# Row sums of four-head maps moved from ScalarE to VectorE, and four tiles per layer accumulated in 256 columns of PSUM

## The chip, the cores and the metric

The kernel runs on one core of a Trainium2 chip. The metric is the device time of one execution in microseconds, as the median of several runs. Times inside an execution come from the hardware profiler.

## The reference

A float32 network of two blocks over 256 tokens of 1024 channels, each block two layers deep. A layer of the first block normalizes, projects with `w_in`, and runs two attentions side by side: a windowed one with sinks (A), and one with three branches (B: compressed, selected, window). What matters here is the masked softmax, which needs the sum over keys of every row:

```
p = exp(scores - m)
p = p / (sum(p, axis=-1) + exp(sink - m))        # attention A
p = p / max(sum(p, axis=-1), TINY)               # the branches of B
```

The attentions' outputs go through `w_branch_a` and `w_branch_b`, are gated with sigmoids of further columns of `h @ w_in`, and go through `w_out`; a convolutional feed-forward part follows. The second block (stick-breaking attention, two SwiGLU parts) is not touched by the change.

## The kernel before, in words

Every engine runs an instruction order that is written out by hand, and the engines wait for each other with semaphores. Each weight is split into a high and a low part (`whi`, `wlo`), each activation too (`hsA`, `hsB`: 256 columns of high part, then 256 of low part). A dense tile (`tile`, lines 1537 and 1540) takes for each step k of the contraction two matmuls into one PSUM bank:

```
high:  out_[:, 0:512]   += whi[k] x (high | low part of the activation)
lower: out_[:, 256:512] += wlo[k] x (high part)
```

The tile is the sum of the two halves of the bank. ScalarE copies the second half into the buffer `low` (`low_copy`), and VectorE adds the first half to it (`tile_sum`, line 967).

The first block's attention is a loop over 18 maps per layer: `MAPS` lists six maps of attention A (branch 0), then for each of six units the selected and the window branch. A unit is either four heads of the first 128 queries with 128 keys each, or two heads of the second 128 queries with 256 keys each; a map always has 128 rows of 512 scores. Maps 0, 3, 6, 7, 12 and 13 have four heads. Step i of the loop holds, on each engine, in this order:

- TensorE: scores of map i (line 1806); a tile of the fourth early gate at i = 1 and 3, the compressed branch's scores at i = 2; transposes of the probabilities of map i - 4 (line 1825), at i = 4 also those of the compressed branch (line 1831); the product with V of map i - 5 (line 1855, with line 1851 for the compressed branch). The first two products wait for `tile_out`, `fourth + 2`: until VectorE has summed both tiles of the fourth gate, which lie in the banks that the products write.
- VectorE: mask, scale and maximum of map i (line 1215), the sink's term (line 1220), then for map i - 1 the wait for `exp_ready`, the sum's last step (line 1232 with sinks, 1230 without) and the reciprocal (line 1233). At i = 2 and 4 it sums the fourth gate's tiles into `tm`; at i = 2 and 3 it works on the compressed branch (lines 1184 to 1199). Two parts of a weight split stand at i = 0 and 1.
- ScalarE: the high part of an attention output, the copy `PT` of transposed probabilities of map i - 4, then the exponentials of map i, one per head, each with `accum_out`, which yields the row sum with an instruction of its own. At i = 1 and 3 it makes the half copies of the fourth gate's tiles.
- GpSimd: scales the probabilities of map i by reciprocal and gate (line 1451).

At the end of the loop TensorE runs two tiles of the first mixing chunk (`fill`, `fill + 1`), four steps each, between the last products with V; ScalarE and VectorE sum them.

`seq.link(...)` on an engine lets the next instruction wait until the linked one has written its result.

Of the kernel before, what the change touches and what calls it, by code (L numbers as in the profile page):

```python
# [10 lines left out]
ALU = mybir.AluOpType  # L11
# [4 lines left out]
P = 128  # L16
# [175 lines left out]
def build(nc, a, out):  # L192
# [208 lines left out]
    PLACED = {p["early"][3][1] + m: 2 + m for p in PLAN.one for m in range(2)}  # L401
    PLACED.update({p["fill"] + m: 4 + m for p in PLAN.one for m in range(2)})

    def mix_order(x):

        return [(0, 0), (1, 0), (0, 1), (1, 1)] if x == 0 else [(0, 0), (0, 1), (1, 0), (1, 1)]
# [180 lines left out]
    def _(act):  # L587
# [22 lines left out]

        def low_copy(t, n=S, scale=1.0):

            act.wait_ge(sum_ready, t + 1)
            if t in EXTRA:
                act.wait_ge(tile_out, t - 3)
            f(low[:, t % 4, 0:n], tile_bank(t)[:, n:2 * n], ACT.Copy, scale=scale).then_inc(low_ready, 1)
# [92 lines left out]
        for L, p in enumerate(PLAN.one):  # L709
# [61 lines left out]
            done = len(MAPS) * L  # L771
            for i in range(len(MAPS) + SKEW + 3):
                m = i - SKEW - 2
                if m == len(MAPS) - 1:
                    low_copy(p["fill"])
                if m in LAST_MAP:
                    o = LAST_MAP.index(m)
                    act.wait_ge(pv_done, done + m + 1)
                    dst, src = o_places(o)
                    f(dst(0), src, ACT.Copy).then_inc(o_hi, 1)  # L780
                m = i - SKEW
                if m == len(MAPS) + 1:
                    low_copy(p["fill"] + 1)
                    split_to(p["early"][3][0] + 3)
                if 0 <= m < len(MAPS):
                    act.wait_ge(pt_ready, done + m + 1)
                    if m >= 2:
                        act.wait_ge(pv_done, done + m - 1)
                    f(PT[:, m % 2, :], bank[6 + m % 2][:, :], ACT.Copy).then_inc(pt_out, 1)
                if m == 0:  # L790
                    act.wait_ge(cmp_t, L + 1)
                    f(PCT, bank[7][:, 0:S], ACT.Copy).then_inc(cmp_t_out, 1)
                if i < len(MAPS):
                    u, br = MAPS[i]
                    nh = len(UNITS[u][2])
                    keys = 512 // nh
                    s_ = st[:, i % RINGP]
                    act.wait_ge(nmax_ready, done + i + 1)
                    if br == 0:
                        f(s_[:, 2, 0:nh], s_[:, 2, 0:nh], ACT.Exp)  # L800
                    for x in range(nh):
                        p_ = PB[:, i % RINGP, x * keys:(x + 1) * keys]
                        ins = f(p_, p_, ACT.Exp, bias=s_[:, 0, x:x + 1], scale=-1.0, accum_out=s_[:, 1, x:x + 1])
                    ins.then_inc(exp_ready, 1)
                if i in (1, 3):
                    low_copy(fourth + i // 2)
                if i == 2:
                    act.wait_ge(cmp_x, L + 1)
                    f(PC[:, :, :, 0:N_CMP], PC[:, :, :, 0:N_CMP], ACT.Exp, scale=SCALE).then_inc(cmp_e, 1)
                if m == len(MAPS) - 1:  # L810
                    split_to(p["early"][3][0] + 3, 0)
# [135 lines left out]
    def _(dve):  # L947
# [14 lines left out]
        def tile_sum(t, dst, n=S, scale=1.0):  # L962

            b = t % 4
            dve.wait_ge(low_ready, t + 1)
            if scale == 1.0:
                v.tensor_tensor(dst, tile_bank(t)[:, 0:n], low[:, b, 0:n], ALU.add).then_inc(tile_out, 1)  # L967
            else:
                v.scalar_tensor_tensor(dst, tile_bank(t)[:, 0:n], scale, low[:, b, 0:n], ALU.mult, ALU.add).then_inc(tile_out, 1)  # L969
# [131 lines left out]
        for L, p in enumerate(PLAN.one):  # L1101
# [32 lines left out]
            for c in range(13):  # L1134
# [9 lines left out]
                elif c in (9, 11):  # L1144
                    j = (c - 9) // 2
                    for n in range(2):
                        tile_sum(p["early"][j][1] + n, gate_place(j)[:, n, :])
                elif c > 8:
                    n, t = c // 2 - 5, p["cmp"][c // 2 - 5][1]
                    dve.wait_ge(low_ready, t + 1)  # L1150
                    dve.wait_ge(cmp_clear, 2 * L + 2)
                    r = slice(0, 4 * N_CMP)
                    v.tensor_tensor(HE[r, n, :], tile_bank(t)[r, 0:P], low[r, t % 4, 0:P], ALU.add).then_inc(tile_out, 1)
                    split_to(c0 + c + 3)
# [48 lines left out]
            for i in range(len(MAPS) + SKEW + 3):  # L1203
# [19 lines left out]
                if 0 <= m < len(MAPS):  # L1223
# [2 lines left out]
                    nh = len(hs)  # L1226
                    s_ = st[:, m % RINGP]
                    dve.wait_ge(exp_ready, done + m + 1)
                    if br:
                        seq.link(v.tensor_scalar(s_[:, 1, 0:nh], s_[:, 1, 0:nh], TINY, None, ALU.max))  # L1230
                    else:
# [288 lines left out]
    def _(pe):  # L1520
# [7 lines left out]
        def tile(t, c, ks, beside=None, n=S):  # L1528
# [5 lines left out]
            for x, (at, rhs) in enumerate(ks):  # L1534

                def high():
                    return mm(out_[:, 0:2 * n], whi[slot][:, at:at + P], rhs[:, 0:2 * n], start=x == 0, stop=False, **g32)  # L1537

                def lower():
                    return mm(out_[:, n:2 * n], wlo[slot][:, at:at + P], rhs[:, 0:n], start=False, stop=False, **g32)  # L1540
                if x % 2:
                    lower()
# [460 lines left out]
```

## Time and profile before

| | us |
|---|---|
| median of 3 runs | 1699.01 (1698.98 to 1699.31) |
| span of the profiled execution, first to last instruction | 1697.7 |
| TensorE busy | 1681.8 (99%) |
| VectorE busy | 1217.0 (72%) |
| ScalarE busy | 1030.9 (61%) |
| GpSimd busy | 694.6 (41%) |

Of the profiled execution's own time only the span is given; the median of the runs is 1.3 us above it. Busy shares are means over the whole span; the attention of the two layers of the first block takes from about 87 to 134 us and from about 459 to 506 us. The granted TensorE clock was full in all of the 40 slices of the page.

### The profile page before, as it was taken

What the parts mean: (1) busy time and instruction counts of PE and PEld (TensorE: products, weight loads), DVE (VectorE), ACT (ScalarE), POOL (GpSimd) and SP (SyncE); (2) the same over time, 40 slices, a digit from 0 to 9 for tenths busy, and PEclk for the clock granted to TensorE, in tenths of its full rate; (3) what the DMA queues carried; (4) which work ended last, traced back from release to release, by engine and by line L of the source; (5) the groups of instructions that cost most, each with busy time, mean ns of one, the idle gap of its engine ahead of it and who ended that gap; (6) DMA issues with size and microseconds to landing.
All of it is one profiled execution on the core that took longest, in us unless ns stands there. A gap on an engine that the chain in (4) does not pass through costs nothing.

```text
span 1697.7 us, 26081 instructions
## 1 busy us (share of the span) xinstructions
PE 1681.8 (99%) x9714; PEld 1441.0 (85%) x9714; DVE 1217.0 (72%) x1832; ACT 1030.9 (61%) x1933; POOL 694.6 (41%) x672
## 2 busy tenths in 40 slices
PE   8999999999999999999999999999999999999998
PEld 7868888889868988889888978888898888788887
DVE  7977799958868799957664757665576647576663
ACT  5687666645786766655553657554565536575543
POOL 4154166602046176506660052673066600517640
PEclk9999999999999999999999999999999999999999
DMA  8925486576807676649656636866496665357662
GB/s 242 240 72 159 135 234 192 174 223 174 208 20 207 162 204 185 214 146 248 188 185 223 202 96 155 227 177 217 142 244 182 190 227 190 108 143 218 186 211 75
DMA packets 416352, 306.70 MB, mean 181 GB/s; under 512 B 10179, under 2 KB 369013, under 8 KB 416226
## 3 DMA queue, kind: packets, MB, share of 16 engines
q1 hardware_dynamic: 415536, 304.51, 61.7%
q8 instruction: 77, 1.26, 0.3%
q0 software_dynamic: 688, 0.53, 0.1%
q14 instruction: 49, 0.40, 0.1%
q10 hardware_dynamic: 2, 0.00, 0.0%
HBM read 303.95 MB, written 1.05 MB: 180 GB/s over the span
## 4 chain that ended last, share of the span: by engine, by line
PE 92%; DVE 4%; ACT 1%; DMA 1%; POOL 1%; issue 1%; SPq 0%; DVEq 0%; POOLq 0%
PE bank L1537 33%; PE bank L1540 16%; PE bank L1651 9%; PE bank L1652 9%; PE bank L1653 9%; PE bank L1603 3%; PE bank L1614 3%; PE bank L1611 3%; DVE whl L959 1%; DMA raw<-in_w_in 1%; PE bank L1584 1%; PE bank L1855 1%; PE bank L1825 1%; DVE PB L1215 1%; PE bank L1573 1%; PE bank L1575 1%
## 5 line engine op out<-in xcount | busy, mean ns | idle before, releaser
L959 DVE TENSOR_TENSOR whl<-raw,whl 128x1024 fp32r<-128x1024 f32 (+2 forms) x572 | 738.8, 1315 | 171.7 <-ACT whl L593 167.1
L1537 PE MATMUL bank<-hsA,whl 128*128 128x512 f32 x2384 | 762.9, 397 | 0.7 <-DVE U L969 0.6
L593 ACT ACTIVATE whl<-raw 128x1024 fp32r<-128x1024 f32 (+2 forms) x572 | 575.4, 1029 | 161.6 <-PE bank L1653 103.9
L1540 PEld LDWEIGHTS bank<-hsA,whl 128*128 128x128 f32 x2384 | 447.9, 188 | 101.4
L1540 PE MATMUL bank<-hsA,whl 128*128 128x256 f32 x2384 | 473.0, 278 | 0.0
L1537 PEld LDWEIGHTS bank<-hsA,whl 128*128 128x128 f32 x2384 | 369.3, 189 | 6.0 <-issue 3.2
L593 ACT ACTIVATE low<-bank 128x256 f32<-128x256 f32 x390 | 145.6, 379 | 274.9 <-PE bank L1537 255.3
L1402 POOL TENSOR_TENSOR HB<-CB,UB 128x256 f32<-128x256 f32 x88 | 123.7, 1405 | 337.9 <-ACT CB L596 337.2
L1651 PE MATMUL bank<-whl,hid 128*128 128x512 f32 x528 | 205.9, 390 | 0.0
L1653 PE MATMUL bank<-whl,hid 128*128 128x512 f32 x528 | 205.4, 389 | 0.0
L1652 PE MATMUL bank<-whl,hid 128*128 128x512 f32 x528 | 205.4, 389 | 0.0
L967 DVE TENSOR_TENSOR UB<-bank,low 128x256 f32<-128x256 f32 x264 | 108.8, 416 | 111.3 <-ACT low L593 111.2
L1403 POOL TENSOR_TENSOR hid<-CB,UB 128x256 fp32r<-128x256 f32 x88 | 145.0, 1648 | 0.0
L1402 POOL TENSOR_TENSOR HB<-CB 128x256 f32<-128x256 f32 x44 | 63.2, 1436 | 139.0 <-ACT CB L596 139.0
L1653 PEld LDWEIGHTS bank<-whl,hid 128*128 128x128 f32 x528 | 99.1, 188 | 20.6
L1652 PEld LDWEIGHTS bank<-whl,hid 128*128 128x128 f32 x528 | 99.1, 188 | 20.4
L1651 PEld LDWEIGHTS bank<-whl,hid 128*128 128x128 f32 x528 | 99.1, 188 | 20.3
L1298 DVE SCALAR_TENSOR_TENSOR CB<-UB,convT,CB 128x256 f32<-128x256 f32 x176 | 114.0, 706 | 0.0
L1404 POOL TENSOR_TENSOR hid<-HB,hid 128x256 fp32r<-128x256 f32 x132 | 109.6, 830 | 10.3
L1614 PE MATMUL bank<-hsA,whl 128*128 128x256 f32 x448 | 92.7, 285 | 0.5 <-DVE whl L959 0.5
L1611 PE MATMUL bank<-hsA,whl 128*128 128x256 f32 x448 | 90.5, 283 | 0.0
L1478 POOL MEMSET CU<- 128x4 f32 x2 | 0.2, 103 | 192.1 <-DVE U L967 192.1
(227 smaller groups left out, 2033.1 us busy)
## 6 DMA issues: line engine op xcount, KB each, us to landing
raw<-in_ffn_w_up SPq DMA_DIRECT2D x176, 512.0 KB, 5.3
raw<-in_ffn_w_down SPq DMA_DIRECT2D x120, 512.0 KB, 4.6
raw<-in_w_in SPq DMA_DIRECT2D x96, 512.0 KB, 6.3
raw<-in_ffn_w_gate SPq DMA_DIRECT2D x88, 512.0 KB, 4.1
raw<-in_w_out SPq DMA_DIRECT2D x32, 512.0 KB, 4.7
raw<-in_ffn_w_down SPq DMA_DIRECT2D x24, 256.0 KB, 3.0
G<-in_norm_g SPq DMA_DIRECT2D x12, 512.0 KB, 8.1
raw<-in_cmp_w SPq DMA_DIRECT2D x8, 512.0 KB, 5.9
```

Of the source, the lines that this page charges most:

```text
L593: return nc.scalar.activation(out_, in_, func, **kw)
L959: v.tensor_tensor(wlo[c_ % RING][:, x:y], raw[:, c_ % RAW, x:y], whi[c_ % RING][:, x:y].bitcast(F32), ALU.subtract)\
L1298: ins = v.scalar_tensor_tensor(y[:, n, :], UB[:, j % 2, n, k:S + k], convT[:, k, at:at + 1], y[:, n, :], ALU.mult, ALU.add)
L1402: g_.tensor_tensor(HB[:, j % 2, :], x, y, ALU.mult)
L1403: seq.link(g_.tensor_tensor(dst[:, 0:S], x, y, ALU.mult))
L1537: return mm(out_[:, 0:2 * n], whi[slot][:, at:at + P], rhs[:, 0:2 * n], start=x == 0, stop=False, **g32)
L1540: return mm(out_[:, n:2 * n], wlo[slot][:, at:at + P], rhs[:, 0:n], start=False, stop=False, **g32)
L1611: return mm(out_, whi[c % RING][:, at(m, k):at(m, k) + P], both(k, 1), start=False, stop=j == 0 and k == KD - 1, **g32)
L1614: return mm(tile_bank(t + m)[:, S:2 * S], wlo[c % RING][:, at(m, k):at(m, k) + P], hsA[:, k, 0:S], start=False, stop=j > 0 and k == KD - 1 ...
L1651: mm(y, hi, whi[s][:, x * HALF:x * HALF + HALF], start=k == k_first, stop=False, **g32)
L1652: mm(y, lo, whi[s][:, x * HALF:x * HALF + HALF], start=False, stop=False, **g32)
L1653: ins = mm(y, hi, wlo[s][:, x * HALF:x * HALF + HALF], start=False, stop=k == k_end, **g32)
```

## The change

In the six four-head maps of each layer ScalarE's exponentials no longer accumulate; VectorE sums the 4 x 128 probabilities of each row with one `tensor_reduce`, linked, ahead of line 1232 or 1230. Four tiles per layer (`ALONE`: both of the fourth early gate, and `fill`, `fill + 1`) are accumulated in the first 256 columns of their bank: the 512-column matmul becomes two of 256 columns with the same weights, and the third goes to the same columns. ScalarE makes no half copy of these tiles; VectorE waits for TensorE and copies the bank. Since ScalarE's count of half copies skips them, the other sums wait for a count that `low_at` corrects.

```diff
+    ALONE = {p[k] + m for p in PLAN.one for k in ("fill",) for m in range(2)} | {p["early"][3][1] + m for p in PLAN.one for m in range(2)}
+
+    def low_at(t):
+
+        return t + 1 - sum(a <= t for a in ALONE)
...
                 m = i - SKEW - 2
-                if m == len(MAPS) - 1:
-                    low_copy(p["fill"])
...
                 if m == len(MAPS) + 1:
-                    low_copy(p["fill"] + 1)
                     split_to(p["early"][3][0] + 3)
...
                     for x in range(nh):
                         p_ = PB[:, i % RINGP, x * keys:(x + 1) * keys]
-                        ins = f(p_, p_, ACT.Exp, bias=s_[:, 0, x:x + 1], scale=-1.0, accum_out=s_[:, 1, x:x + 1])
+                        if nh == 4:
+                            ins = f(p_, p_, ACT.Exp, bias=s_[:, 0, x:x + 1], scale=-1.0)
+                        else:
+                            ins = f(p_, p_, ACT.Exp, bias=s_[:, 0, x:x + 1], scale=-1.0, accum_out=s_[:, 1, x:x + 1])
                     ins.then_inc(exp_ready, 1)
-                if i in (1, 3):
-                    low_copy(fourth + i // 2)
...
         def tile_sum(t, dst, n=S, scale=1.0):
             b = t % 4
-            dve.wait_ge(low_ready, t + 1)
+            if t in ALONE:
+                dve.wait_ge(sum_ready, t + 1)
+                v.tensor_copy(dst, tile_bank(t)[:, 0:n]).then_inc(tile_out, 1)
+                return
+            dve.wait_ge(low_ready, low_at(t))
...
                     dve.wait_ge(exp_ready, done + m + 1)
+                    if nh == 4:
+                        seq.link(v.tensor_reduce(s_[:, 1, :], PB[:, m % RINGP, :].rearrange("p (h k) -> p h k", h=4), AX_X, ALU.add))
                     if br:
...
                 def high():
+                    if t in ALONE:
+                        mm(out_[:, 0:n], whi[slot][:, at:at + P], rhs[:, 0:n], start=x == 0, stop=False, **g32)
+                        return mm(out_[:, 0:n], whi[slot][:, at:at + P], rhs[:, n:2 * n], start=False, stop=False, **g32)
                     return mm(out_[:, 0:2 * n], whi[slot][:, at:at + P], rhs[:, 0:2 * n], start=x == 0, stop=False, **g32)
                 def lower():
+                    if t in ALONE:
+                        return mm(out_[:, 0:n], wlo[slot][:, at:at + P], rhs[:, 0:n], start=False, stop=False, **g32)
                     return mm(out_[:, n:2 * n], wlo[slot][:, at:at + P], rhs[:, 0:n], start=False, stop=False, **g32)
```

## Rows read from the trace of the kernel before

**Rows 1.** The page, busy time and share of the span, instructions of each engine.
```profile
PE 1681.8 (99%) x9714; PEld 1441.0 (85%) x9714; DVE 1217.0 (72%) x1832; ACT 1030.9 (61%) x1933; POOL 694.6 (41%) x672
```

**Rows 2.** Busy time by stretch: length, then PE, PEld, DVE, ACT, POOL (instructions), clock, DMA.
```profile
98.00:104.00 6.00, 5.30 (x46) 3.24 (x44) 5.64 (x31) 5.80 (x24) 3.30 (x8) 1.00 0.00 0
110.00:116.00 6.00, 6.00 (x59) 3.99 (x58) 4.04 (x27) 5.90 (x22) 4.08 (x8) 1.00 0.00 0
131.94:171.94 40.00, 40.00 (x236) 34.81 (x235) 33.04 (x43) 29.42 (x60) 19.59 (x18) 1.00 0.63 184
```

**Rows 3.** Timeline of TensorE, first layer: start, duration, line, count [idle before, releaser].
```profile
99.60 0.44 PE L1831 MATMUL bank<-const,U 128*128 128x128 f32 x2 [0.70 <-DVE U L1199]
...
100.66 0.63 PE L1825 MATMUL bank<-const,PB 128*128 128x128 f32 x4
101.29 0.65 PE L1855 MATMUL bank<-PT,V 128*64 128x256 f32 x4
...
102.52 0.66 PE L1825 MATMUL bank<-const,PB 128*128 128x128 f32 x4
103.10 0.66 PE L1855 MATMUL bank<-PT,V 128*64 128x128 f32 x8
...
108.78 0.66 PE L1855 MATMUL bank<-PT,V 128*64 128x128 f32 x8 [0.18 <-ACT PT L593]
...
110.00 0.66 PE L1825 MATMUL bank<-const,PB 128*128 128x128 f32 x4
```

**Rows 4.** Timeline of VectorE, first layer.
```profile
91.69 0.16 DVE L1220 TENSOR_TENSOR st<-st,sink 128x2 f32<-128x2 f32 x1
91.77 0.15 DVE L1232 TENSOR_TENSOR st<-st 128x4 f32<-128x4 f32 x1
...
95.39 0.41 DVE L1187 TENSOR_REDUCE stc<-U 128x16 f32<-128x240 f32 x1
95.83 0.17 DVE L1188 TENSOR_SCALAR stc<-stc 128x16 f32<-128x16 f32 x1
...
100.75 0.40 DVE L967 TENSOR_TENSOR tm<-bank,low 128x256 f32<-128x256 f32 x1
```

**Rows 5.** VectorE's groups by form: out<-in, shapes, count, busy us, mean ns.
```profile
L1169 DVE TENSOR_TENSOR VC<-bank,const 128x512 f32<-128x512 f32 x2 | 1.4, 692 | 0.0
L1093 DVE COPY convT<-bank 128x88 f32<-128x88 f32 x3 | 0.5, 233 | 0.0
L1095 DVE COPY posT<-bank 128x128 f32<-128x128 f32 x1 | 0.3, 275 | 0.0
```

**Rows 6.** Timeline of ScalarE, first layer.
```profile
102.38 0.20 ACT L596 ACTIVATE st<-st 128x2 f32<-128x2 f32 x1
...
104.51 0.20 ACT L596 ACTIVATION_READ_ACCUMULATOR PB<-PB,st 128x1 f32 x1
104.60 0.39 ACT L596 ACTIVATE PB<-PB,st 128x128 f32<-128x128 f32 x1
...
108.09 0.59 ACT L593 ACTIVATE PT<-bank 128x512 f32<-128x512 f32 x1
```

**Rows 7.** Timeline of TensorE: a run of 256-column matmuls, and a dense tile.
```profile
209.32 0.28 PE L1614 MATMUL bank<-hsA,whl 128*128 128x256 f32 x1
209.44 0.28 PE L1611 MATMUL bank<-hsA,whl 128*128 128x256 f32 x1
...
222.24 0.62 PE L1537 MATMUL bank<-hsA,whl 128*128 128x512 f32 x2
...
222.93 0.63 PE L1537 MATMUL bank<-hsA,whl 128*128 128x512 f32 x2
```

**Rows 8.** Timeline of TensorE, second layer.
```profile
471.02 0.44 PE L1831 MATMUL bank<-const,U 128*128 128x128 f32 x2 [0.69 <-DVE U L1199]
```

**Rows 9.** Line 1112 on VectorE: duration ns minimum/median/maximum, first and last start.
```profile
L1112 DVE TENSOR_TENSOR U<-cq,tm x14: 425/606/877, 30.7 to 445.1; 128x256 f32<-128x256 f32 x14
```

**Rows 10.** Timeline of GpSimd, first layer.
```profile
106.38 1.74 POOL L1451 TENSOR_SCALAR PB<-PB,st,gates 128x128 f32<-128x128 f32 x4 [1.39 <-DVE st L1233]
```

More of the change, by code:

```diff
@@ L611, in low_copy @@
         def low_copy(t, n=S, scale=1.0):
+            assert t not in ALONE
             act.wait_ge(sum_ready, t + 1)
@@ L1149, in _ @@
                     n, t = c // 2 - 5, p["cmp"][c // 2 - 5][1]
-                    dve.wait_ge(low_ready, t + 1)
+                    dve.wait_ge(low_ready, low_at(t))
                     dve.wait_ge(cmp_clear, 2 * L + 2)
```

## The prediction

> **What bounds the kernel now.** I read the page first, then the busy time by stretches, then the timelines of the stretch that the change touches, engine by engine. The page says that TensorE is busy for 99% of the span [rows 1]; all its idle time is some 16 us, so a change can give a lot back only by taking TensorE work away, and this one takes none. The stretches say where TensorE's holes are in the first layer's attention: 0.70 us are missing from 98 to 104 us, nothing from 110 to 116, and nothing in the 40 us behind the attention [rows 2]. The timeline of TensorE names the holes: it waits 0.70 us for VectorE's compressed-branch probabilities (line 1199) at 99.60, and 0.18 us for ScalarE's copy of transposed probabilities at 108.78 [rows 3]. The second layer repeats this 371.4 us later, with 0.69 us at 471.02 [rows 8].
>
> Who ends last in that stretch is VectorE. From 98 to 104 us it is busy for 5.64 of 6 us [rows 2], and the rest of the time is the short gap behind its linked instructions; its timeline shows no wait for another engine in those 6 us. So whatever is added to VectorE's order there arrives at everything behind it. A second place matters as much, although no wait is booked on it: the first product with V (line 1855) at 101.29 may start only when VectorE has emptied both banks of the fourth gate tile. The second of these sums starts at 100.75 and takes 0.40 us [rows 4], so it ends at 101.15, and the product starts 0.14 us later. Transposes normally hand over after 0.58 us (102.52 to 103.10); here it took 0.63 (100.66 to 101.29) [rows 3]. The product was therefore already held, by some 0.05 us, by this sum.
>
> **VectorE: the reductions.** Per layer six maps have four heads: maps 0, 3, 6, 7, 12 and 13. For each, VectorE now adds up 128x512 before it can go on. The trace has the same operation on 240 elements: 0.41 us, and the linked instruction behind it starts 0.44 us after it [rows 4]. It has no reduction of 512; an elementwise operation on 512 elements took 0.692 us [rows 5]. Per element that is (0.692 - 0.41) / (512 - 240) = 1.04 ns, one element at a time, so I take 0.69 + 0.03 for the link = 0.72 us. It stands where the sink sum starts now, 0.08 us behind line 1220 [rows 4], and pushes all that follows by its full length. Bounds: 0.44 us from below, were 512 elements as quick as the 240; from above 0.72 x 606/425 = 1.03 us, if it is stretched as the median addition of line 1112 is against the shortest one [rows 9].
>
> The Trainium skill ("VectorE: DVE Perf Modes", the TRN2 errata section) gives 58 cycles plus one per element for operands in SBUF; by that the reduction would be an estimated 0.59 us and the whole sum below 0.4 us less. The 240-element row does not fit it (it gives 0.31, the trace has 0.41), so the measurement decides.
>
> **VectorE: the tile copies.** Four additions per layer become copies from PSUM. The trace has copies of 88 columns (233 ns) and 128 columns (275 ns) [rows 5]: 1.05 ns a column, so 256 columns take 275 + 128 x 1.05 = 410 ns, against 400 for the addition. Nothing is saved; half the length (0.2 us) would be the bound below. Nor does the earlier release help: VectorE was not waiting for ScalarE's half copy at the two fourth-gate sums, and at the two filler sums (from 132 us on) TensorE has no hole that an earlier copy could fill [rows 2].
>
> **ScalarE.** It loses two half copies ahead of the first probabilities, two after the attention, and four accumulator reads per four-head map. A read holds up the next exponential by about 0.09 us (104.51 to 104.60) [rows 6], so at least 0.36 us go per map. ScalarE is not what ends last once VectorE is later, except at 108.78, which is settled below.
>
> **TensorE.** A filler matmul of 512 columns becomes two of 256 with one more weight load: 8 steps for each of two gate tiles, 4 for each of two filler tiles, 24 per layer. In a run of 256-column matmuls, each with its own weights, one starts every 0.12 us; a step of 512 + 256 takes 0.69/2 = 0.345 us [rows 7]. Three of 256 give 0.36, so 0.015 us a step. The 16 steps of the gate tiles lie ahead of the wait at 99.60 and are hidden by it; if that cover were gone they would cost 0.24 us. The 8 steps of the fillers are exposed: 0.12 us at most, I take 0.05 us per layer.
>
> **The sum.** Reading the first layer's order forward:
> The reduction of map 0 comes ahead of line 1199, so the wait at 99.60 lasts to 100.32, and TensorE is 0.72 us late. The reduction of map 3 comes ahead of the second fourth-gate copy: it starts 2 x 0.72 = 1.44 us later and ends at 100.75 + 1.44 + 0.41 = 102.60; the first product with V starts at 102.74 instead of 101.29, so TensorE is 1.45 us late, half of it by a second stall which the trace of before does not have.
> ScalarE gets map 5's maximum 1.45 us late (it took it at 102.38 [rows 6]), sheds eight accumulator reads (maps 6 and 7, 0.72 us) before it ends the copy which began at 108.09, and is there 0.73 us late. TensorE, 1.45 us late, no longer waits for it, so the 0.18 us are absorbed: 1.45 - 0.18 = 1.27 us.
> The reductions of maps 6, 7, 12 and 13 are hidden. VectorE is busy for 4.04 of 6 us there [rows 2], a step of TensorE lasts about 1.8 us, and a map's transposes come four steps after its scores. For the tightest, map 6: GpSimd ended it at 106.38 + 1.74 = 108.12 [rows 10] and its transposes began at 110.00 [rows 3], 1.88 us of slack; its reduction moves GpSimd by 1.45 + 0.72 at worst, TensorE by 1.27, which leaves some 1.0 us. If that cover were gone, each would cost up to 0.72 us.
> Behind the attention TensorE runs without a hole, so nothing is given back: 1.27 + 0.05 = 1.32 us per layer, 2.6 us for two. The profiled execution has a span of 1697.7 us, which becomes 1700.3; the runs' median lies 1.3 us above that span (1699.01), and I put the same there: **1701.6 us**.
>
> **Rivals.**
> *The second stall doesn't bind.* If the product with V can start after the first delay alone, TensorE is 0.72 - 0.18 = 0.54 us late per layer, about 1.2 us in all with the fillers: 1700.2. Against it: the 0.63 us above, and no idle time on VectorE to soften it. A reduction of the lower bound gives nearly the same: 2 x 0.44 - 0.18 = 0.70 us per layer, 1700.5.
> *ScalarE's relief is what counts.* If the reductions cost nothing on the path, the most to be had is the two holes, 0.88 us per layer, 1.8 us: 1697.2. Against it: VectorE's 5.64 of 6 us. Even this is too small to be told from no change (0.2%, 3.4 us, is about what a measurement of this kernel can tell).
> *The reductions are stretched by GpSimd, slower.* Line 1112 takes 425 ns at its shortest and 606 at its median [rows 9], while GpSimd multiplies next to it. GpSimd scales probabilities while map 3 is reduced. With 1.03 us each, a layer loses 2 x 1.03 - 0.18 + 0.05 = 1.93 us, 3.9 in all: 1702.9. It decides from 2d - 0.13 = 1.7, that is d = 0.92 us per reduction. Against it: line 1112 reads two tensors in SBUF and a reduction reads one; but no row shows a reduction beside GpSimd for its whole length, so the rival keeps a fair chance.
> The Trainium skill ("GPSIMD Engine Reference", Specifications) says that GpSimd contends with VectorE instructions that have two SBUF inputs or run in a two-port mode. By that rule a reduction with its one input would not be stretched and the rival would fall; no run here shows it.
>
> **How the numbers follow.** Forecast as summed 0.62, the smaller loss (no second stall or a quicker reduction) 0.15, the stretched reductions or a like loss on VectorE 0.17, ScalarE's relief 0.06. The stretch ends above 3.4 us; the forecast and the smaller loss within it; half of the relief's chance I leave for a gain beyond what the holes show. So faster 0.03, same 0.80, slower 0.17. The range goes from just below the smaller losses, 1700.0, to just above the stretched case, 1703.2; it leaves out the relief and some of the upper tail.
>
> **What would show it.** After: six reductions of about 0.69 us per layer on VectorE, no accumulator reads for 128x128 exponentials; TensorE's wait for line 1199 about 1.4 us instead of 0.70; a new wait of about 0.7 us at the first product with V, for VectorE's copy; the wait of 0.18 us gone; three 256-column matmuls in about 0.35 us. The prediction is wrong if the reductions are much shorter or longer than 0.7 us, if the new wait is missing, or if TensorE shows holes after map 6.

## The result, and the profile after

| | before | after |
|---|---|---|
| median of 20 runs, us | 1698.72 (1698.2 to 1700.55) | 1702.7 (1701.06 to 1706.58) |
| span of the profiled execution, us | 1697.7 | 1701.5 |

The ratio is 1.0024, with a 95% interval of 1.0017 to 1.003: the change makes the kernel 4.0 us slower. The forecast was 2.6 us slower, 1701.6 us, and its range, 1700.0 to 1703.2, holds the time. The time was forecast 1.1 us too low and the loss 1.4 us too small; the two differ because the forecast started from the median of three runs, 0.3 us above that of twenty. The loss lies a little over the bound of 0.2% that the prediction set between same and slower, and the interval holds that bound.

The page of after (busy time and share of each engine, to be read against [rows 1]) shows the exchange: ScalarE is busy for 5 us less, VectorE for 5.5 us more, TensorE as long as before.

```profile
PE 1681.9 (99%) x9762; PEld 1443.4 (85%) x9762; DVE 1222.5 (72%) x1844; ACT 1025.7 (60%) x1877; POOL 693.2 (41%) x672
```

The waits of TensorE in the attention after, both layers together (what waited, for whom: us in total, times, the longest); before they were 1.4 us in two for line 1199 and 0.4 in two for ScalarE's `PT` [rows 3, 8].

```profile
PE bank L1847 <- DVE U L1208: 2.6, 2, 1.3
PE bank L1871 <- DVE tm L972: 1.5, 2, 0.8
PE bank L1871 <- DVE hsB L1260: 0.4, 2, 0.2
```

The first two are the longer wait and the new wait that the prediction named. The third was not foreseen: the product with V waits for line 1260, VectorE's low part of the attention's heads (line 1249 before).

The timeline of TensorE after, first layer, against [rows 3]. Line 1841 is the transposes, line 1871 the product with V, line 1549 the first filler tile:

```profile
101.00 0.44 PE L1847 MATMUL bank<-const,U 128*128 128x128 f32 x2 [1.26 <-DVE U L1208]
...
103.41 0.65 PE L1871 MATMUL bank<-PT,V 128*64 128x256 f32 x4 [0.75 <-DVE tm L972]
...
108.27 0.66 PE L1841 MATMUL bank<-const,PB 128*128 128x128 f32 x4
109.06 0.65 PE L1871 MATMUL bank<-PT,V 128*64 128x256 f32 x4
110.28 0.66 PE L1841 MATMUL bank<-const,PB 128*128 128x128 f32 x4
111.14 0.66 PE L1871 MATMUL bank<-PT,V 128*64 128x128 f32 x8 [0.20 <-DVE hsB L1260]
...
132.63 0.39 PE L1549 MATMUL bank<-hsB,whl 128*128 128x256 f32 x1
```

The same places before, the transposes and the fourth product, and the first filler tile:

```profile
106.14 0.66 PE L1825 MATMUL bank<-const,PB 128*128 128x128 f32 x4
106.73 0.65 PE L1855 MATMUL bank<-PT,V 128*64 128x256 f32 x4
...
130.27 0.50 PE L1537 MATMUL bank<-hsB,whl 128*128 128x512 f32 x1
```

The wait of 0.75 us stands at 103.41, where it was forecast. The wait of 0.18 us for ScalarE's `PT` is gone, but at the same product (111.14) there is one of 0.20 for `hsB`. The product before it, at 109.06, shows no idle time, yet it starts 0.79 us behind its transposes instead of 0.58 or 0.59: it is held too, behind the modelled end of the transposes.

The timeline of VectorE after, against [rows 4]. Line 1178 opens the attention, line 1239 is the new reduction, line 972 the copy of a gate tile, line 1260 the low part of the heads:

```profile
88.44 0.69 DVE L1178 TENSOR_TENSOR VC<-bank,const 128x512 f32<-128x512 f32 x1
...
92.46 0.68 DVE L1239 TENSOR_REDUCE st<-PB 128x4 f32<-128x512 f32 x1
93.18 0.16 DVE L1243 TENSOR_TENSOR st<-st 128x4 f32<-128x4 f32 x1
...
102.87 0.39 DVE L972 COPY tm<-bank 128x256 f32<-128x256 f32 x1
...
107.64 0.69 DVE L1239 TENSOR_REDUCE st<-PB 128x4 f32<-128x512 f32 x1
...
108.66 0.26 DVE L1260 TENSOR_TENSOR hsB<-bank,hsB 128x128 fp32r<-128x128 f32 x1
...
109.52 0.68 DVE L1239 TENSOR_REDUCE st<-PB 128x4 f32<-128x512 f32 x1
...
110.73 0.26 DVE L1260 TENSOR_TENSOR hsB<-bank,hsB 128x128 fp32r<-128x128 f32 x1
```

From the reduction's start to the next instruction it is 0.72 us (92.46 to 93.18), as forecast. The last four rows show the unforeseen wait being made: each low part now stands behind a reduction, ends at 108.66 + 0.26 = 108.92 and 110.99, and the products start at 109.06 and 111.14, about 0.15 us after. The timeline of VectorE before has the `VC` addition, then line 1230 (the sum's last step for map 6, where a reduction now starts) and the same two low parts:

```profile
87.74 0.69 DVE L1169 TENSOR_TENSOR VC<-bank,const 128x512 f32<-128x512 f32 x1
...
105.89 0.17 DVE L1230 TENSOR_SCALAR st<-st 128x4 f32<-128x4 f32 x1 [0.51 <-ACT PB L596]
...
106.19 0.26 DVE L1249 TENSOR_TENSOR hsB<-bank,hsB 128x128 fp32r<-128x128 f32 x1
...
108.37 0.26 DVE L1249 TENSOR_TENSOR hsB<-bank,hsB 128x128 fp32r<-128x128 f32 x1
```

Before, the first of the low parts starts 0.30 us behind that step (105.89 to 106.19); after, it starts 1.02 us behind the reduction's start (107.64 to 108.66).

To measure the stage itself, I take the time from the start of the `VC` addition (line 1169 before, 1178 after) to the first filler matmul, in the same execution: 44.19 us after (132.63 - 88.44) and 42.53 before (130.27 - 87.74). In the second layer it is 44.23 and 42.52. The products with V, counted from the same start, show where the 1.66 and 1.71 us arise:

| product with V, us from the `VC` addition's start | 1st | 2nd | 3rd | 4th | 5th | 6th |
|---|---|---|---|---|---|---|
| before, layer 1 | 13.55 | 15.36 | 17.18 | 18.99 | 21.04 | 22.85 |
| after, layer 1 | 14.97 | 16.78 | 18.61 | 20.62 | 22.70 | 24.51 |
| difference | +1.42 | +1.42 | +1.43 | +1.63 | +1.66 | +1.66 |

All of it has arisen by the fifth product, and nothing is added or given back after. The reductions of maps 12 and 13, which come later, cost nothing.

### The profile page after: what moved, and what is told of

It is laid out like the page before. It is cut to its first block, busy times and chain, and to the rows that moved or that the text cites. A ratio compares the mean times of both kernels' runs of the same rounds, so it can differ in the third digit from the quotient of the medians.

```text
span 1701.5 us, 26133 instructions
## 1 busy us (share of the span) xinstructions
PE 1681.9 (99%) x9762; PEld 1443.4 (85%) x9762; DVE 1222.5 (72%) x1844; ACT 1025.7 (60%) x1877; POOL 693.2 (41%) x672
## 4 chain that ended last, share of the span: by engine, by line
PE 91%; DVE 5%; DMA 1%; POOL 1%; ACT 1%; issue 1%; SPq 0%; DVEq 0%; POOLq 0%
PE bank L1551 32%; PE bank L1556 16%; PE bank L1667 9%; PE bank L1668 9%; PE bank L1669 9%; PE bank L1619 3%; PE bank L1630 3%; PE bank L1627 3%; DVE whl L964 1%; DMA raw<-in_w_in 1%; PE bank L1600 1%; PE bank L1871 1%; PE bank L1841 1%; DVE PB L1224 1%; PE bank L1589 1%
## 5 line engine op out<-in xcount | busy, mean ns | idle before, releaser
L1551 PE MATMUL bank<-hsA,whl 128*128 128x512 f32 x2352 | 751.6, 397 | 0.0
L1556 PEld LDWEIGHTS bank<-hsA,whl 128*128 128x128 f32 x2352 | 441.9, 188 | 100.1
L1556 PE MATMUL bank<-hsA,whl 128*128 128x256 f32 x2352 | 466.6, 278 | 0.0
L1551 PEld LDWEIGHTS bank<-hsA,whl 128*128 128x128 f32 x2352 | 364.1, 189 | 4.1 <-issue 2.3
L599 ACT ACTIVATE low<-bank 128x256 f32<-128x256 f32 (+1 forms) x382 | 142.9, 379 | 279.2 <-PE bank L1551 259.8
L1630 PE MATMUL bank<-hsA,whl 128*128 128x256 f32 x448 | 92.6, 284 | 0.5 <-DVE whl L964 0.5
L1627 PE MATMUL bank<-hsA,whl 128*128 128x256 f32 x448 | 90.5, 283 | 0.0
```

Of the source, the lines that this page charges most:

```text
L599: return nc.scalar.activation(out_, in_, func, **kw)
L1627: return mm(out_, whi[c % RING][:, at(m, k):at(m, k) + P], both(k, 1), start=False, stop=j == 0 and k == KD - 1, **g32)
L1630: return mm(tile_bank(t + m)[:, S:2 * S], wlo[c % RING][:, at(m, k):at(m, k) + P], hsA[:, k, 0:S], start=False, stop=j > 0 and k == KD - 1 ...
```

## The experiments

The theory after the result was: the reductions lengthen VectorE's order, and that order holds TensorE at three kinds of place (line 1208's probabilities, the gate tiles' banks, the banks that the heads' low part frees). The rivals: the tiles are what costs; the late reductions are hidden as forecast, and the rest of the loss lies elsewhere; TensorE or a reduction itself is slower. Stage lengths are as above, for layers 1 and 2, from the profiled execution; the ratio is against the kernel before on the same chip. The medians are of eleven runs, of six for e2 and five for e11.

| kernel | median us, before beside it | ratio (95%) | stage, layer 1 and 2 |
|---|---|---|---|
| e1_tiles_only | 1698.53, 1698.79 | 0.9999 (0.999 to 1.0008) | 42.52, 42.53 |
| e2_sums_only | 1704.06, 1698.79 | 1.0033 (1.0022 to 1.0045) | 46.60, 46.60 |
| e3_late_sums | 1699.24, 1698.79 | 1.0001 (0.9992 to 1.001) | 42.77, 42.78 |
| e4_first_sums | 1701.78, 1698.79 | 1.0021 (1.0012 to 1.003) | 43.97, 43.96 |
| e5_heads_first | 1702.63, 1698.96 | 1.0024 (1.0015 to 1.0033) | 45.16, 43.91 |
| e6_copy_first | 1702.43, 1698.96 | 1.0022 (1.0013 to 1.003) | 44.21, 44.19 |
| e7_after_late_split | 1699.52, 1698.96 | 1.0005 (0.9996 to 1.0014) | 42.99, 42.80 |
| e8_before_late_split | 1697.87, 1698.96 | 0.9993 (0.9984 to 1.0002) | 41.94, 41.96 |
| e9_heads_copy_first | 1701.77, 1698.75 | 1.0017 (1.0008 to 1.0026) | 43.89, 43.91 |
| e10_all_orders | 1698.88, 1698.75 | 0.9999 (0.999 to 1.0008) | 42.67, 42.66 |
| e11_sums_twice | 1708.88, 1698.75 | 1.0059 (1.0047 to 1.0072) | 47.22, 46.92 |
| e12_best | 1697.77, 1698.75 | 0.9994 (0.9985 to 1.0003) | 41.97, 41.98 |

**The tiles alone (e1_tiles_only).** The exponentials accumulate again and VectorE makes no reduction; the four tiles stay as changed.

```diff
-                        if nh == 4:
+                        if False:
...
-                    if nh == 4:
+                    if False:
```

> The four 256-column tiles per layer alone; the exponentials keep their accumulators and VectorE makes no reductions. If the loss comes from VectorE's order (theory A: two reductions ahead of the compressed branch's probabilities and of the second fourth-gate copy, and two more ahead of the low parts of the heads), the tiles are nearly free: 0 to +0.3 us against the kernel before, and TensorE waits 0.7 us for the compressed probabilities as before. If the extra weight loads and the narrower matmuls slow TensorE (theory B), it keeps 2 us or more of the 4.

The stage is as long as before. The timeline of TensorE in this kernel shows the gate tiles' longer steps inside the first wait, which is 0.54 us instead of the 0.70 of [rows 3]:

```profile
99.94 0.44 PE L1847 MATMUL bank<-const,U 128*128 128x128 f32 x2 [0.54 <-DVE U L1208]
```

So 0.16 us of longer gate tiles are hidden (0.24 was the prediction's sum), and ScalarE's saved copies give nothing. The filler tiles lie behind the stage's end: from the first of their matmuls to the first one that takes `hsA` it is 6.54 us here and in the kernel after, 6.48 before, 0.06 us per layer. The tiles are not what costs.

**The reductions alone (e2_sums_only).** The tiles as before, ScalarE's half copies with them.

```diff
-    ALONE = {p[k] + m for p in PLAN.one for k in ("fill",) for m in range(2)} | {p["early"][3][1] + m for p in PLAN.one for m in range(2)}
+    ALONE = set()
...
+                if m == len(MAPS) - 1:
+                    low_copy(p["fill"])
...
+                    low_copy(p["fill"] + 1)
...
+                if i in (1, 3):
+                    low_copy(fourth + i // 2)
```

> The reductions alone, with 512-column tiles and ScalarE's half copies as before. Theory A: +3.2 to +4 us against the kernel before, with a wait of 1.3 to 1.4 us for the compressed probabilities, one of about 0.7 us at the first product with V, and a first filler tile that starts about 1.6 us late in each layer. Theory B: +2 us or less.

The waits are those of the kernel after, 1.42 and 0.76 us (the first is longer by the 0.16 us of e1). But the stage lasts 2.4 us longer still, in both layers. Busy time by stretches of 2 us in this execution (columns as in [rows 2]: the granted clock is the third from last) shows why:

```profile
102.00:104.00 2.00, 1.24 (x10) 0.74 (x8) 1.93 (x7) 1.67 (x6) 0.93 (x3) 0.78 0.00 0
104.00:106.00 2.00, 2.00 (x14) 1.29 (x11) 0.94 (x8) 1.45 (x6) 1.43 (x4) 0.50 0.00 0
...
110.00:112.00 2.00, 2.00 (x19) 1.27 (x20) 1.79 (x9) 1.96 (x7) 0.93 (x3) 1.00 0.00 0
```

At the second wait TensorE's granted clock falls from 1.00 to 0.50, from 2.4 to 1.2 GHz, and is back from about 110 us. In the profiled execution of the kernel after it stayed at 1.00. The median lies 1.3 us above the upper end of what was expected. In the one run of this kernel with a mean clock of 1.000 (the granted clock averaged over the whole run) the time is 1701.55 us, like the kernel after in its own runs at 1.000.

**Late and first reductions apart (e3_late_sums, e4_first_sums).** VectorE sums only maps 6, 7, 12 and 13 in the one, only maps 0 and 3 in the other; the rest accumulate on ScalarE. The tiles stay as changed.

```diff
-                        if nh == 4:
+                        if i in (6, 7, 12, 13):
...
-                    if nh == 4:
+                    if m in (6, 7, 12, 13):
```

> The change, but maps 0 and 3 keep their accumulators; VectorE reduces only maps 6, 7, 12 and 13. Theory A: the wait for the compressed probabilities is 0.7 us and the one at the first product with V is gone, but the reductions of maps 6 and 7 make the low parts of the heads late, and the products with V of maps 3 and 4 wait for them: 0.2 to 0.4 us a layer, +0.4 to +0.9 us in all with the fillers. The prediction took these four reductions as hidden; by that the time would be 0.3 us below the kernel before.

> The change, but only maps 0 and 3 are reduced; the other four-head maps keep their accumulators. Theory A: 1.45 us a layer at the first product with V as in the change; ScalarE sheds nothing in maps 6 and 7, so its wait of 0.18 us at the product of map 4 stays: +2.9 to +3.2 us in all, that is, most of the loss. If the later four reductions carried the loss, it would be below +1.5 us.

The late ones cost 0.24 to 0.26 us per layer, the first ones 1.44. Together that is 1.68 to 1.70, the 1.66 and 1.71 of the kernel after. TensorE's timelines, first of e3, then of e4:

```profile
107.51 0.65 PE L1871 MATMUL bank<-PT,V 128*64 128x256 f32 x4 [0.15 <-DVE hsB L1260]
109.59 0.66 PE L1871 MATMUL bank<-PT,V 128*64 128x128 f32 x8 [0.21 <-DVE hsB L1260]
```

```profile
103.06 0.65 PE L1871 MATMUL bank<-PT,V 128*64 128x256 f32 x4 [0.75 <-DVE tm L972]
110.56 0.66 PE L1871 MATMUL bank<-PT,V 128*64 128x128 f32 x8 [0.18 <-ACT PT L599]
```

Without the first reductions only the two `hsB` waits are left; without the late ones these are gone and the old wait for `PT` is back, since ScalarE keeps the accumulator reads of maps 6 and 7. So the late reductions are not all hidden, and which waits they make is shown.

**The low part ahead of the reduction (e5_heads_first).** At the four steps where a late reduction stands, VectorE makes the low part of the heads first; `heads(m)` is the removed lines as a function.

```diff
+                if i in (7, 8, 13, 14):
+                    heads(i - SKEW - 2)
...
-                m = i - SKEW - 2
...
-                if m in LAST_MAP:
-                    o = LAST_MAP.index(m)
-                    dve.wait_ge(o_hi, 12 * L + o + 1)
-                    dst, src = o_places(o)
-                    v.tensor_tensor(dst(1), src, dst(0).bitcast(F32), ALU.subtract).then_inc(o_done, 1)
+                if i not in (7, 8, 13, 14):
+                    heads(i - SKEW - 2)
```

> The change, with VectorE making the low part of a head (line 1260 of the change) ahead of the reduction in the steps that reduce maps 6, 7, 12 and 13. If those two reductions cost time only by making the low parts late, the products with V of maps 3 and 4 no longer wait, and each layer gets back about 0.4 us: 0.8 us below the change, some +2.6 to +2.9 us against the kernel before where the clock is not reduced, which is the sum of the prediction. If the lateness there has another cause (ScalarE or GpSimd), it stays at the change's time.

In the second layer the fifth product starts 22.25 us behind the `VC` addition, against 21.03 before and 22.74 after: +1.22, which is the first product's +1.47 less the 0.25 us that the old `PT` wait had cost that step. The prediction had 1.27. The stage there is 0.32 us shorter than in the kernel after (43.91 against 44.23). The sixth product then loses 0.17 us again (24.23 - 22.84 = +1.39): see e9. In the first layer the clock fell in this execution, and the stage took 45.16 us, 1.25 more than in the second (busy time by stretches, columns as above):

```profile
102.00:104.00 2.00, 1.25 (x8) 0.37 (x6) 1.90 (x10) 1.15 (x6) 1.41 (x4) 0.68 0.00 0
104.00:106.00 2.00, 2.00 (x13) 1.60 (x12) 0.97 (x9) 1.45 (x6) 0.93 (x2) 0.50 0.04 8
```

Over all its runs the kernel is no faster than the kernel after: the expected 0.8 us is not seen in the median (1702.63), and nine of its eleven runs have a mean clock below 1.000.

**The second gate copy ahead of map 3's reduction (e6_copy_first).**

```diff
+                if i == 4:
+                    tile_sum(fourth + 1, gate_place(3)[:, 1, :])
...
-                if i in (2, 4):
+                if i == 2:
```

> The change, with the second fourth-gate copy ahead of the reduction of map 3, nothing else. The wait of 0.75 us at the first product with V goes. If the loss were the sum of single waits, 1.4 us would come back. By the theory of one VectorE order that is too long, nothing comes back: the order up to the low part of the second head is as long as before, and the product of map 3 waits for it instead, about 1.65 us late a layer, +3.2 to +3.5 us in all; less only as far as the clock falls more rarely.

The 0.75 us at the first product are gone, and nothing is won. TensorE's timeline in e6:

```profile
99.63 0.44 PE L1849 MATMUL bank<-const,U 128*128 128x128 f32 x2 [1.29 <-DVE U L1208]
105.17 0.66 PE L1873 MATMUL bank<-PT,V 128*64 128x128 f32 x8 [0.25 <-ACT PT L599]
107.67 0.65 PE L1873 MATMUL bank<-PT,V 128*64 128x256 f32 x4 [0.63 <-DVE hsB L1262]
109.74 0.66 PE L1873 MATMUL bank<-PT,V 128*64 128x128 f32 x8 [0.20 <-DVE hsB L1262]
```

The first product is early, 14.19 us behind the `VC` addition instead of 14.97; the third then waits 0.25 us for ScalarE's `PT`, and the fourth is held by VectorE, at 107.67 - 87.03 = 20.64 us, where it was at 20.62 in the kernel after. That place is set by VectorE's order up to it, which is as long as it was; which wait comes first on the way makes no difference.

**Both orders at once (e9_heads_copy_first),** the edits of e5 and e6 together.

```diff
+                if i in (7, 8, 13, 14):
+                    heads(i - SKEW - 2)
+                if i == 4:
+                    tile_sum(fourth + 1, gate_place(3)[:, 1, :])
```

> The change with both orders at once: the low parts of the heads ahead of the reductions of maps 6, 7, 12 and 13, and the second fourth-gate copy ahead of the reduction of map 3. If the second copy and the low parts are two places where the same late VectorE order is met, neither order alone gives the whole back, but both do: only the first hole is longer (by 0.72 us), and from VectorE's first attention instruction to the first filler matmul a layer takes 43.2 to 43.4 us (42.5 before, 44.2 with the change): +1.4 to +1.8 us in all. If the gains just add up to those of the two alone (0.3 and 0), 43.9 us a layer, +2.8 us.

The expected 43.2 to 43.4 us did not come: it is 43.9 us per stage, the other case that was named, and what e5 had where its clock stayed up. TensorE's timeline, then VectorE's, in e9:

```profile
106.00 0.66 PE L1878 MATMUL bank<-PT,V 128*64 128x128 f32 x8 [0.25 <-ACT PT L599]
112.09 0.66 PE L1878 MATMUL bank<-PT,V 128*64 128x128 f32 x8 [0.60 <-DVE hsB L1216]
```

```profile
107.24 0.29 DVE L1216 TENSOR_TENSOR hsB<-bank,hsB 128x128 fp32r<-128x128 f32 x1 [0.55 <-ACT hsB L599]
107.44 0.68 DVE L1250 TENSOR_REDUCE st<-PB 128x4 f32<-128x512 f32 x1
...
109.38 0.68 DVE L1250 TENSOR_REDUCE st<-PB 128x4 f32<-128x512 f32 x1
...
111.54 0.40 DVE L1216 TENSOR_TENSOR hsB<-bank,hsB 128x256 fp32r<-128x256 f32 x1
```

The moved low part waits 0.55 us for ScalarE's high part, and from 107.24 to 111.54 VectorE has no further idle time booked: the two reductions, 1.4 us, now stand ahead of the low part of map 3, which ends at 111.94, and the sixth product starts at 112.09. That is 24.21 us behind the `VC` addition, against 24.23 in e5's second layer. So the same place holds both. In all four kernels with this order (e9, e10, e12, and e5's second layer) the sixth product starts 4.84 to 4.86 us behind the start of the moved low part of map 1, whether that waited 0.3 us for ScalarE (e5, e12) or 0.55 (e9, e10). So the product follows that low part; that ScalarE's high part is what makes it late I read from the timeline, and no run takes that wait away.

**The weight split moved behind the attention's start (e7_after_late_split, e8_before_late_split).** VectorE makes two parts of a weight split (1.19 to 1.22 us each) in the first two steps of the loop. e7 makes them at steps 17 and 18 in the kernel after, e8 in the kernel before.

```diff
-                if i < 2:
-                    split_to(p["early"][3][0] + 2, i)
+                if i in (17, 18):
+                    split_to(p["early"][3][0] + 2, i - 17)
```

> The change, with the two parts of a weight split that VectorE makes in steps 0 and 1 (1.1 us each) moved to steps 17 and 18. If VectorE's order is what ends last, the two reductions ahead are paid for: no wait for the compressed probabilities, a wait of some 0.6 us at the first product with V, which then starts as early as before, and 0.2 to 0.3 us a layer from the low parts: 0 to +0.7 us against the kernel before, 3.4 us below the change, and no fall of the clock in the attention. If the loss came from anything but VectorE's order, it stays.

> The kernel before, with the same two parts of the split moved. Both holes of TensorE in the attention (0.70 and 0.18 us) should close: -1.5 to -1.8 us against the kernel before. If the first hole had another cause behind VectorE, only a part of it: 0 to -0.5 us.

With 2.4 us off VectorE ahead of line 1208 the first wait is gone in both. e7 gets back 1.2 to 1.4 us per layer and ends with no clear difference from the kernel before; it keeps the waits of 0.75, 0.15 and 0.21 us. e8 keeps one, 0.19 us for `PT`, which was expected to close as well, and has a stage 0.56 to 0.59 us shorter than before. Its time is 1.1 us lower, less than expected, with an interval that holds 1.

**All three orders in the kernel after (e10_all_orders),** the lines of e9 and the late split.

```diff
-                if i < 2:
-                    split_to(p["early"][3][0] + 2, i)
-                if i in (2, 4):
+                if i in (17, 18):
+                    split_to(p["early"][3][0] + 2, i - 17)
+                if i == 2:
```

> The same with the two split parts moved to steps 17 and 18 as well. VectorE's order then is shorter than before up to the compressed probabilities: no hole for them, 41.7 to 42.0 us a layer, -1.0 to -1.6 us against the kernel before, with the whole of the change's computation. If ScalarE or GpSimd is the next bound, 42.5 us and no difference.

The expected gain did not come here either. TensorE's timeline in e10 has the two waits shown for e9, and only these:

```profile
104.20 0.66 PE L1878 MATMUL bank<-PT,V 128*64 128x128 f32 x8 [0.26 <-ACT PT L599]
110.29 0.66 PE L1878 MATMUL bank<-PT,V 128*64 128x128 f32 x8 [0.60 <-DVE hsB L1216]
```

The stage is 0.14 us longer than before: what the first hole's end gave is taken at the sixth product.

**The first reductions made twice (e11_sums_twice).** VectorE sums maps 0 and 3 two times over, with the same result.

```diff
-                    if nh == 4:
+                    for _ in range(2 if m in (0, 3) else 1 if nh == 4 else 0):
```

> The change, with the reductions of maps 0 and 3 each made twice (the second gives the same values). If each reduction costs its 0.72 us on the path, a layer is 1.44 us longer still, 45.6 us where the clock stays, +6.3 us in all; the first two holes together reach 3.4 us. If the fall of the clock follows such holes, the granted clock falls in more of the executions than in the change's (13 of 20 below 1.0), and the median lies above +6.3 by what it costs, up to 2.4 us a layer. If half of the reductions' cost is hidden, +5 us.

The timeline of TensorE in e11 and, below it, two stretches of its busy time:

```profile
101.23 0.47 PE L1847 MATMUL bank<-const,U 128*128 128x128 f32 x2 [2.00 <-DVE U L1208]
104.36 1.12 PE L1871 MATMUL bank<-PT,V 128*64 128x256 f32 x4 [0.46 <-DVE tm L972]
```

```profile
100.00:102.00 2.00, 0.77 (x4) 0.57 (x6) 1.88 (x8) 1.63 (x5) 0.66 (x2) 0.88 0.00 0
102.00:104.00 2.00, 1.90 (x8) 0.85 (x6) 1.88 (x6) 1.37 (x7) 0.00 (x0) 0.50 0.00 0
```

The first product starts 104.36 - 87.93 = 16.43 us behind the `VC` addition, 1.46 later than after; two more reductions of 0.72 make 1.44. A reduction there arrives in full. The second wait is no longer than 0.46 us because TensorE, already at the lower clock, works for 2.67 us between the two waits, where it took 1.66 in the kernel after. The whole is 6.2 us slower than the kernel after (1708.88 against 1702.7), where the four extra reductions explain 2.9: the clock fell in both layers, and all five runs have a mean clock of 0.995 or 0.996. Of the kernel after it is 14 of 20 runs that are below 1.000, not 13 as the expectation has it.

**The late reductions with both remedies (e12_best).** The kernel before with the tiles of the change, the reductions of maps 6, 7, 12 and 13 alone, e5's order and e7's late split; the lines are shown against the kernel before.

```diff
+                        if i in (6, 7, 12, 13):
+                            ins = f(p_, p_, ACT.Exp, bias=s_[:, 0, x:x + 1], scale=-1.0)
...
+                if i in (7, 8, 13, 14):
+                    heads(i - SKEW - 2)
...
+                    if m in (6, 7, 12, 13):
+                        seq.link(v.tensor_reduce(s_[:, 1, :], PB[:, m % RINGP, :].rearrange("p (h k) -> p h k", h=4), AX_X, ALU.add))
...
+                if i in (17, 18):
+                    split_to(p["early"][3][0] + 2, i - 17)
```

> What the runs point to: the 256-column tiles, the split parts moved, reductions in maps 6, 7, 12 and 13 alone with the low parts ahead of them; maps 0 and 3 keep their accumulators. The split's move gave 0.57 us a layer; with the reductions, ScalarE should no longer hold up the product of map 4 by 0.19 us: 41.7 to 41.8 us a layer, -1.4 to -1.7 us against the kernel before. If that wait comes back as one for VectorE, 41.95 us and -1.1 us.

The profile books no wait of TensorE in the attention, but one hold is left. TensorE's transposes and sixth product in e12, then the low part of map 3 on VectorE:

```profile
109.07 0.66 PE L1846 MATMUL bank<-const,PB 128*128 128x128 f32 x4
109.86 0.66 PE L1876 MATMUL bank<-PT,V 128*64 128x128 f32 x8
```

```profile
109.31 0.41 DVE L1216 TENSOR_TENSOR hsB<-bank,hsB 128x256 fp32r<-128x256 f32 x1
```

The product starts 0.79 us behind its transposes instead of 0.59, and 0.14 us behind the low part's end. So the wait for `PT` at the fifth product is gone, but as much comes back as one for VectorE at the sixth, the second case that was named. The stage is 0.55 us shorter than before, the time 1.0 us, with an interval that holds 1. e8, the kernel before with nothing but the late split, gets the same stage (41.94 and 41.96), so nothing of e12's gain needs the change.

## Why the prediction was right or wrong

**What bounds the stage: right.** VectorE's order ends last from the first step on, and what is put into it arrives behind it. e11 shows it with the change's own suspect doubled.

**The reduction: right.** 0.72 us with its link, where 0.72 was forecast. All twelve, by the view of one line (minimum/median/maximum in ns):

```profile
L1239 DVE TENSOR_REDUCE st<-PB x12: 677/680/687, 92.5 to 495.3; 128x4 f32<-128x512 f32 x12
```

The Trainium skill ("VectorE: DVE Perf Modes", the TRN2 errata section), which was weighed with 58 cycles and an estimated 0.59 us, says in the same section that a fixed term of about 150 cycles was measured. By that the estimates are 0.69 us for 512 elements and 0.41 for 240; the trace agrees with both (0.68 here, 0.41 in [rows 4]).

**The stretch by GpSimd: did not come.** The reduction at 109.52 lies wholly within four GpSimd instructions that run one behind the other (timeline of GpSimd after), and it took 0.68 us like the others:

```profile
108.85 1.73 POOL L1462 TENSOR_SCALAR PB<-PB,st,gates 128x128 f32<-128x128 f32 x4 [1.74 <-DVE st L1244]
```

The Trainium skill ("GPSIMD Engine Reference", Specifications) names such contention for VectorE instructions with two SBUF inputs or in a two-port mode; the trace agrees, since the reduction has one input and was not stretched. Line 1112, with two, took 0.43 us alone (at 37.87 before) and 0.79 beside GpSimd (at 31.98). The size of that rival, 1702.9 us, came nearly true by other causes.

**The second stall: right, and the rival without it wrong.** Forecast 1.45 us late at the first product, measured 1.42 and 1.47 by the products' starts, with the new wait of 0.75 us. The first wait alone grew by 0.56 and 0.60 us, not 0.72, because the longer gate tiles fill 0.16 us of it (e1).

**The copies and tiles: right.** The copies of the gate tiles took 0.39 to 0.40 us (0.41 forecast), a step of three 256-column matmuls 0.36 us, and the fillers cost 0.06 us per layer (0.05 forecast). TensorE's timeline after, a gate tile:

```profile
89.72 0.28 PE L1549 MATMUL bank<-hsA,whl 128*128 128x256 f32 x1
89.84 0.28 PE L1550 MATMUL bank<-hsA,whl 128*128 128x256 f32 x1
```

**"The reductions of maps 6, 7, 12 and 13 are hidden": this step failed for maps 6 and 7.** It followed GpSimd's scaling and the transposes, and these did hold: GpSimd ends map 6 at 108.85 + 1.73 = 110.58, and its transposes begin at 112.36. What the step left out stands next in VectorE's order behind a reduction: the low part of an earlier map's heads, which frees the bank that the product two maps later writes. This low part starts 0.72 us further behind the exponentials than before (1.02 instead of 0.30). ScalarE's exponentials are 0.37 us shorter and take half of that back. Counted from the `VC` addition, the two low parts come 1.77 and 1.66 us later than before, TensorE 1.42. So the fourth product is held by 0.20 us, and the fifth as long as the old `PT` wait had held it. The 0.18 us that the sum took off are not saved, and 0.20 more are lost: at the fifth product TensorE is 1.66 and 1.71 us late where 1.27 was forecast. That is 0.8 us in two layers. e3 shows the wait alone, and e5 that it goes when the low part stands first (0.17 us come back there at the sixth product). Holes behind map 6 were one of the prediction's own signs of being wrong, and the wait at 111.14 is one. For maps 12 and 13 the step was right.

**What was not priced: the clock.** Two stages of +1.66 and +1.71 and the fillers' 2 x 0.06 make 3.5 us of the 4.0. The runs of the kernel after at a mean clock of 1.000 have a median of 1701.74 us (six runs, +3.0); the seven at 0.998 or less have 1702.68 to 1706.58. At the holes that the change lengthens a lower clock is seen in some executions (e2, e5, e11). That this is the rest is argued from these runs, and its size stays open: 0.5 us if it is what the stages leave of the 4.0, 1.0 if it is what the runs at 1.000 leave. No run holds the clock up, and the profiled execution of the kernel after does not show a fall.

**ScalarE's relief: nothing,** as forecast. Four exponentials without accumulators take 1.27 us in one group, where the four with their reads took 1.64 (104.22 to 105.86 before). From the `VC` addition the copy `PT` that used to be waited for comes 0.68 us later than before (109.47 - 88.44 against 108.09 - 87.74), where 0.73 was forecast, so that wait does go. e1 shows that the saved half copies give nothing, and e3, with four maps' reads saved too, that the waits for `hsB` cost as much as the old wait for `PT` and 0.25 us more.

```profile
106.34 1.27 ACT L602 ACTIVATE PB<-PB,st 128x128 f32<-128x128 f32 x4
```

**That the range holds the time is in part luck.** The reduction, the second stall and the tiles came as summed. The room above 1701.6 had been given, at a chance of 0.17, to reductions stretched by GpSimd "or a like loss on VectorE". The stretch did not come. The low parts' 0.8 us are such a loss, but the sum had put them at nothing, and a lower clock in some runs, which took the rest of that room, was not priced.

## What to carry to other kernels

When work is put on the engine whose order ends last, list everything that stands behind it in that order until its next idle time, with each semaphore that frees a bank or a buffer; checking the direct consumers is not enough. Taking away the wait that shows is worth nothing when the order behind it is as long as it was: what helps is to move work out of that stretch of the engine's order altogether, as the late split did. A new hole of a microsecond or two in a long-busy TensorE can cost more than its length, since the clock may fall at it (e2, e5, e11).

## What the runs showed of the hardware that was not expected

At two waits of 1.3 to 1.4 and 0.75 us, with one or two microseconds of work between them, the granted clock of TensorE fell in some executions to 0.50 (1.2 of 2.4 GHz) for about 3 to 7 us, and not in others of the same kernel or with the same waits (the profiled executions of the kernel after and of e4). Where it fell (e2 in both layers, e5 in the first), it fell during the second wait, by an estimate from the clock's mean in stretches of 1 us. One fall cost 1.25 us (e5, first layer against second) or 2.4 us (e2 against the kernel after, both layers). With a first hole of 2.0 us (e11) it fell at that hole already, in both layers, before the second one: the mean clock is 0.75 from 101 to 102 us, where the hole ends at 101.23, and 0.50 from 477 to 478 us, where it ends at 477.39. All five runs of e11 had a mean clock of 0.995 or 0.996.

Where the waits stood further apart, as in e6 and e9, no run was below 0.999, and with short waits alone, as in e1 and e3, none either. e4, with the same two long waits as the kernel after, had five of eleven runs at 0.998 or less. It is no sharp line: of the kernel before, 2 of 33 runs beside e5 to e8 had a mean clock of 0.998 (median 1702.04 us), and of e7, whose longest wait in the attention is 0.75 us, one of 11. Nor does the mean clock account for every long run: one of e6 took 1706.31 us at 0.999.
